# The last expert step of a mixture of experts is added to the tokens by a selection matrix on TensorE

## What was changed

Step 18 (`LAST`) is not scattered to `yscratch` any more in the usual case; a branch for unusually full experts still does it. Instead, a matrix for each token tile, `lateT`, holds a token's weight where a row of step 18 belongs to it; VectorE makes the five matrices during steps 0 to 4 and TensorE turns them in steps 6 and 7. `late_results` multiplies `ye` of step 18 by them into PSUM. The loads of `got` wait for the scatters of steps 0 to 17, are all issued by SyncE, and `got[1]` lies in another buffer. The weights of the loaded rows are zero where a token's row is one of step 18 (`mix_got`), and ahead of step 3's gather zero rows are scattered to step 18's places in `yscratch`. In step 18 TensorE runs `downs(17)` before `gates_ups(18)`. At the end, only tile 1 takes its loaded rows on TensorE; tiles 0, 2, 3 and QT take them on VectorE, all four before the first `final`; tiles 0, 2 and QT then add `late_results` from PSUM on VectorE (`last_added`), and to tile 3's `late_results` TensorE adds `h`.

```diff
...
-        got = [cut(0, NT, D, base=k1), cut(0, NT, D)]
+        got = [cut(0, NT, D, base=k1), cut(0, NT, D, base=mg_flat)]
...
-        LAST_TILES = list(range(NT))
-        FINALS = [0, 2, 1, 3, QT]
-        ON_PE, SUMS = (1, 3), (0, 2, QT)
+        LAST = NUSUAL - 1
+        LAST_TILES = [0, 1, 2, 3, QT]
+        FINALS = [1, 0, 2, QT, 3]
+        ON_PE, WITH_H, SUMS = (1,), (3,), (0, 2, 3, QT)
+        IN_PSUM = ON_PE + WITH_H
+        ADDED = [i for i in FINALS if i not in IN_PSUM]
+        LATE_AT = {6: (0, 1, 2), 7: (3, QT)}
         HALVES = [slice(0, D // 2), slice(D // 2, D)]
+        SUM_AT = {1: slot(J_MOE + 4 * LAST), 0: slot(J_MOE + 4 * LAST + 1), 2: slot(J_MOE + 4 * LAST + 2),
+                  3: slot(J_MOE + 4 * LAST + 3), QT: slot(J_MOE + 4 * LAST + 1)}
 
         def summed(i):
-            return ps[:, ON_PE.index(i), :]
+            return SUM_AT[i][0:TS[i], :]
+
+        def late_by_token(i):
+            return lateT[:, i * P:(i + 1) * P]
+
+        def late_turn(p, n):
+            return slot(J_MOE + 4 * p + 1)[:, 640 + n * P:640 + (n + 1) * P]
...
-                sp.wait_ge(s_ye[s], 16 * ((NUSUAL + 1 - s) // 2))
+                sp.wait_ge(s_ye[s], 16 * ((LAST + 1 - s) // 2))
             with sp.If(more < NE):
                 for s in range(2):
                     sp.wait_ge(s_ye[s], 16 * ((NPAIR + 1 - s) // 2))
             for i in LAST_TILES:
-                sp.dma_start(got[0][0:TS[i], i, :], a["yscratch"][i * P:i * P + TS[i], :]).then_inc(s_got[i], 16)
+                for x in range(2):
+                    sp.dma_start(got[x][0:TS[i], i, :], a["yscratch"][x * T + i * P:x * T + i * P + TS[i], :]).then_inc(s_got[i], 16)
...
+            def scatter(p, src):
+                return pool.indirect_dma_start(a["yscratch"][0:2 * T, :], bass.IndirectOffsetOnAxis(ap=slots_of[:, 1, blocks_of(p):blocks_of(p) + 1], axis=0), src, None,
+                                               bounds_check=2 * T - 1, oob_is_err=False)
+
+            def nothing_at_last():
+                scatter(LAST, xe[3]).then_inc(s_xe[3], 16)
+                pool.wait_ge(s_xe[3], 16)
+
             def rows_out(p):
                 result_of(pool, J_MOE + 4 * p + 2, J_MOE + 4 * p + 3)
-                pool.indirect_dma_start(a["yscratch"][0:2 * T, :], bass.IndirectOffsetOnAxis(ap=slots_of[:, 1, blocks_of(p):blocks_of(p) + 1], axis=0), ye[p % 2], None,
-                                        bounds_check=2 * T - 1, oob_is_err=False).then_inc(s_ye[p % 2], 16)
+                scatter(p, ye[p % 2]).then_inc(s_ye[p % 2], 16)
 
             def rows_of(p0, p1):
                 for p in range(p0, min(p0 + 4, p1)):
                     if p >= 4:
                         take(pool, J_MOE + 4 * (p - 4))
+                    if p == 3:
+                        nothing_at_last()
                     rows_in(p)
                 for p in range(p0, p1):
                     if p + 4 < p1:
                         take(pool, J_MOE + 4 * p)
                         rows_in(p + 4)
-                    rows_out(p)
+                    if p != LAST:
+                        rows_out(p)
 
             rows_of(0, NUSUAL)
             pool.wait_ge(s_eid, 2)
             more = more_blocks(pool)
             with pool.If(more < NE):
+                rows_out(LAST)
...
             more = more_blocks(act)
-            for s in range(2):
-                act.wait_ge(s_ye[s], 16 * ((NUSUAL + 1 - s) // 2))
             with act.If(more < NE):
                 experts(NUSUAL, NPAIR)
-                for s in range(2):
-                    act.wait_ge(s_ye[s], 16 * ((NPAIR + 1 - s) // 2))
-            for i in LAST_TILES:
-                act.dma_start(got[1][0:TS[i], i, :], a["yscratch"][T + i * P:T + i * P + TS[i], :]).then_inc(s_got[i], 16)
             for n, i in enumerate(FINALS):
                 r = on(h, i)
-                if i in ON_PE:
-                    act.wait_ge(s_added, ON_PE.index(i) + 1)
+                if i in IN_PSUM:
+                    act.wait_ge(s_added, n + 1)
                 else:
-                    act.wait_ge(s_hy, SUMS.index(i) + 1)
-                nc.scalar.activation(got[0][r, i, :], summed(i) if i in ON_PE else h[r, i, :], ACT.Square, accum_out=ss[r, 2, i:i + 1]).then_inc(s_sq, 1)
+                    act.wait_ge(s_hy, len(SUMS) + ADDED.index(i) + 1)
+                nc.scalar.activation(got[0][r, i, :], summed(i) if i in IN_PSUM else h[r, i, :], ACT.Square, accum_out=ss[r, 2, i:i + 1]).then_inc(s_sq, 1)
...
+            def late_weights():
+
+                both = mix[:, :, :].rearrange("p n t -> p (n t)")
+                st.do(V.tensor_scalar(late[:, :], late_at[:, :], 0.0, None, ALU.is_lt))
+                st.do(V.scalar_tensor_tensor(late[:, :], late_at[:, :], float(P), late[:, :], ALU.is_ge, ALU.add))
+                st.do(V.tensor_tensor(mix_got[:, :, :].rearrange("p n t -> p (n t)"), both, late[:, :], ALU.mult))
+                for n, i in enumerate(ON_PE):
+                    for x in range(2):
+                        V.tensor_scalar(diag[n][x], ident[:, :], mix_got[:, x, i:i + 1], None, ALU.mult).then_inc(s_diag, 1)
+
+            def late_rows(i):
+                r, m = on(h, i), late_by_token(i)
+                st.do(V.tensor_scalar(late_one[r, :], row_128[r, :], late_at[r, NT + i:NT + i + 1], mix[r, 1, i:i + 1], ALU.is_equal, ALU.mult))
+                st.do(V.tensor_scalar(m[r, :], row_128[r, :], late_at[r, i:i + 1], mix[r, 0, i:i + 1], ALU.is_equal, ALU.mult))
+                st.do(V.tensor_tensor(m[r, :], m[r, :], late_one[r, :], ALU.add))
...
-                give(V.tensor_copy(hidT[s], slot(j + 1)[:, 512:512 + P]), j + 1)
+                last = V.tensor_copy(hidT[s], slot(j + 1)[:, 512:512 + P])
+                for n, i in enumerate(LATE_AT.get(p, ())):
+                    last = V.tensor_copy(late_by_token(i)[:, 0:TS[i]], late_turn(p, n)[:, 0:TS[i]])
+                give(last, j + 1)
...
+                    if p == 0:
+                        late_weights()
+                    if p < NT:
+                        late_rows(p)
...
-                st.do(V.scalar_tensor_tensor(h[r, i, :], got[0][r, i, :], mix[r, 0, i:i + 1], h[r, i, :], ALU.mult, ALU.add))
-                V.scalar_tensor_tensor(h[r, i, :], got[1][r, i, :], mix[r, 1, i:i + 1], h[r, i, :], ALU.mult, ALU.add).then_inc(s_hy, 1)
-
-            rows_added(0)
+                st.do(V.scalar_tensor_tensor(h[r, i, :], got[0][r, i, :], mix_got[r, 0, i:i + 1], h[r, i, :], ALU.mult, ALU.add))
+                V.scalar_tensor_tensor(h[r, i, :], got[1][r, i, :], mix_got[r, 1, i:i + 1], h[r, i, :], ALU.mult, ALU.add).then_inc(s_hy, 1)
+
+            def last_added(i):
+                r = on(h, i)
+                dve.wait_ge(s_hy, SUMS.index(i) + 1)
+                dve.wait_ge(s_added, FINALS.index(i) + 1)
+                V.tensor_tensor(h[r, i, :], h[r, i, :], summed(i), ALU.add).then_inc(s_hy, 1)
+
+            for i in SUMS:
+                rows_added(i)
+            last_added(FINALS[1])
             final(0)
-            rows_added(2)
-            rows_added(QT)
-            for n in range(1, NT):
+            last_added(FINALS[2])
+            final(1)
+            last_added(FINALS[3])
+            for n in range(2, NT):
                 final(n)
...
-                pe.wait_ge(s_xe[p % 4], 16 * (p // 4 + 1))
+                pe.wait_ge(s_xe[p % 4], 16 * (p // 4 + 1 + (p % 4 == 3)))
...
             def hidden(p):
                 pe.wait_ge(s_hid, p + 1)
+                for n, i in enumerate(LATE_AT.get(p, ())):
+                    tr(late_turn(p, n)[:, 0:TS[i]], late_by_token(i)[on(h, i), :], ident[on(h, i), on(h, i)])
                 tr(slot(J_MOE + 4 * p + 1)[:, 512:512 + P], hid[p % 2], ident[:, :]).then_inc(s_hidT, 1)
...
+                    if p == LAST:
+                        downs(p - 1)
                     gates_ups(p)
-                    if p > p0:
+                    if p == LAST:
+                        residual(ON_PE[0])
+                    if p > p0 and p != LAST:
                         downs(p - 1)
                     hidden(p)
                     if p + 2 < p1:
                         turn(p + 2)
                 downs(p1 - 1)
 
+            def residual(i, start=True):
+                for c in HALVES:
+                    last = mm(summed(i)[:, c], ident[on(h, i), on(h, i)], h[on(h, i), i, c], start=start, stop=not start, skip_group_check=True)
+                return last
+
             experts(0, NUSUAL)
             pe.wait_ge(s_eid, 2)
             more = more_blocks(pe)
-            last = J_MOE + 4 * (NUSUAL - 1)
+            last = J_MOE + 4 * LAST
             result_of(pe, last, last + 1, last + 2, last + 3)
             with pe.If(more < NE):
                 experts(NUSUAL, NPAIR)
                 last = J_MOE + 4 * (NPAIR - 1)
                 result_of(pe, last, last + 1, last + 2, last + 3)
-
-            for s in range(2):
```

(56 more changed lines are left out.)

## What the kernel has to compute

```python
def hier_moe(xn, w_rg, b_rg, w_re, b_re, w_gate, w_up, w_down):
    ...
    top_v, top_i = lax.top_k(le_g, TOP_K_IN_GROUP)             # 2 experts a token
    w_tok = jax.nn.softmax(top_v, axis=-1) * jnp.take_along_axis(p_grp, g_star[:, None], axis=1)
    eid = g_star[:, None] * EXP_PER_GROUP + top_i
    comb = jnp.sum(jax.nn.one_hot(eid, N_EXPERTS, dtype=jnp.float32) * w_tok[..., None], axis=1)
    hid = jax.nn.silu(jnp.einsum('nd,edf->nef', xf, w_gate)) * jnp.einsum('nd,edf->nef', xf, w_up)
    y = jnp.einsum('nef,efd->nd', hid * comb[..., None].astype(hid.dtype), w_down)
    return y.reshape(shp)
...
h_p = h_p + hier_moe(rms_norm(h_p, g_ffn[l]), *moe_w)          # the same for h_s
y_prompt = rms_norm(h_p, g_final)                              # the same for y_sample
```

## Baseline

| | before |
|---|---|
| time of the profiled execution, us | 829.77 |
| its span, us | 828.0 |
| mean granted TensorE clock | 0.983 of full speed |
| TensorE busy, us (share of the span) | 774.4 (94%) |
| VectorE busy, us | 375.8 (45%) |
| ScalarE busy, us | 220.5 (27%) |
| GpSimd busy, us | 166.9 (20%) |
| read from HBM / written, MB | 132.00 / 21.14 |

### Profiler output for the unedited kernel

How to read it: one execution, slowest core, us unless ns; L and a number is a source line. 1 busy time by engine, 2 the same in 40 slices (tenths; PEclk the granted TensorE clock), 3 DMA queues, 4 the chain that set the end, 5 groups by cost and what they waited for, 6 DMA issues and landing times.

```text
span 828.0 us, 11541 instructions
## 1 busy us (share of the span) xinstructions
PE 774.4 (94%) x4479; PEld 541.6 (65%) x4479; DVE 375.8 (45%) x799; ACT 220.5 (27%) x480; POOL 166.9 (20%) x270
## 2 busy tenths in 40 slices
PE   5999999997999999999999999999999899998763
PEld 3657778876766667777767777774456855555431
DVE  2201899999778880111006552231227632222106
ACT  3000324252256662233125640000001112221113
POOL 2338447100200006000005420002000213222010
PEclk9999999998999999999999999999999999999889
DMA  9676445130270005152214529703105999999847
GB/s 314 166 15 189 140 102 159 45 112 1 68 277 2 2 2 180 51 179 76 77 51 132 177 89 297 288 1 115 51 26 208 385 386 413 406 405 395 322 149 263
DMA packets 87505, 138.98 MB, mean 168 GB/s; under 512 B 25493, under 2 KB 60465, under 8 KB 86287
## 3 DMA queue, kind: packets, MB, share of 16 engines
q1 hardware_dynamic: 71439, 101.41, 35.7%
q0 software_dynamic: 11392, 32.71, 13.3%
q10 hardware_dynamic: 4616, 4.08, 1.6%
HBM read 132.00 MB, written 21.14 MB: 185 GB/s over the span
## 4 chain that ended last, share of the span: by engine, by line
PE 79%; DMA 8%; DVE 7%; issue 4%; SPq 1%; ACT 1%; ACTq 0%; POOL 0%; DVEq 0%; POOLq 0%
PE ps L1914 17%; PE ps L2099 15%; PE ps L2357 7%; PE ps L2435 6%; PE ps L1938 5%; PE ps L2012 4%; PE ps L2451 3%; DMA mgT<-w_up 2%; PE ps L2142 2%; PE ps L2117 2%; DVE cv L1399 2%; PE ps L2130 2%; DMA arena<-w_up 2%; DMA arena<-yscratch 2%; PE ps L2425 1%
## 5 line engine op out<-in xcount | busy, mean ns | idle before, releaser
L2099 PE MATMUL ps<-xT,keep 128*128 128x288 f32 x512 | 126.9, 408 | 0.8 <-ACT h L1210 0.5
L2099 PEld LDWEIGHTS ps<-xT,keep 128*128 128x128 f32 x512 | 96.7, 190 | 27.2 <-ACT h L1210 0.9
L1914 PE MATMUL ps<-xT,arena 128*128 128x288 f32 x384 | 95.4, 408 | 0.6 <-DVE keep L1492 0.6
L1914 PEld LDWEIGHTS ps<-xT,arena 128*128 128x128 f32 x384 | 72.3, 190 | 20.0 <-issue 0.8
L1399 DVE SCALAR_TENSOR_TENSOR cv<-keep,cv 128x512 f32<-128x512 f32 x120 | 83.7, 749 | 1.4
L2357 PE MATMUL ps<-arena,xT 128*128 128x512 f32 x128 | 55.4, 592 | 0.0
L2435 PE MATMUL ps<-keep,mgT 128*64 128x256 f32 x224 | 42.9, 396 | 2.1 <-DMA mgT<-w_up 2.1
L1938 PE MATMUL ps<-mgT,xT 128*128 128x512 f32 (+1 forms) x128 | 44.4, 507 | 0.0
L2357 PEld LDWEIGHTS ps<-arena,xT 128*128 128x128 f32 x128 | 24.2, 190 | 29.2 <-issue 29.1
L842 ACT ACTIVATE mgT<-ps 64x512 f32<-64x512 f32 x56 | 33.1, 591 | 32.3 <-PE ps L1992 31.7
L1280 ACT ACTIVATE keep<-h 128x1024 f32<-128x1024 f32 (+1 forms) x5 | 5.3, 1057 | 130.1 <-DVE h L1705 121.5
(11 more groups left out here) (409 smaller groups left out, 1337.7 us busy)
## 6 DMA issues: line engine op xcount, KB each, us to landing
arena<-w_down SPq DMA_DIRECT2D x19, 512.0 KB, 16.7
keep<-w_in SPq DMA_DIRECT2D x16, 512.0 KB, 3.9
arena<-w_gate SPq DMA_DIRECT2D x15, 512.0 KB, 8.6
arena<-w_up SPq DMA_DIRECT2D x15, 512.0 KB, 12.2
keep<-w_gate SPq DMA_DIRECT2D x14, 512.0 KB, 11.5
keep<-w_up SPq DMA_DIRECT2D x14, 512.0 KB, 17.0
h<-x_prompt SPq DMA_DIRECT2D x8, 512.0 KB, 5.2
arena<-w_in SPq DMA_DIRECT2D x8, 512.0 KB, 8.0
```

The lines of the kernel that those rows point to most:

```text
L1914: last = mm(tokens(j)[:, b, :], weights(k), halves(x[:, k, :])[:, b, :], start=k == 0, stop=k == n_k - 1)
L2099: last = mm(out[:, 0:half], wmg[n // 2 % 3][:, k, :], xT[:, k, (n % 2) * half:(n % 2 + 1) * half], start=k == 0, stop=k == KD - 1, skip_gr ...
```

## Expected

Bound by the weight stream until 787.9 us, then a chain of step 18, scatter, loads and VectorE's adding and scaling. Sum -2.3 + 5.8 + 0.4, about 3.9 us slower: 835.7 us, range 831.8 to 838.6.

## On the chip

Change in run time: +1.2%.

The changed kernel took 843.09 us (median of four runs, 841.63 to 843.30) against 831.99 us (830.76 to 834.29): a ratio of 1.0124, 95% interval 1.0101 to 1.0146. It is 11 us slower, and the prediction, 835.7 us with a range to 838.6, had the direction and missed the size.

What follows compares the result with a forecast made beforehand.

Steps and rivals of the forecast that it cites:

- VectorE's tail: After the last row addition on VectorE: three additions from PSUM at 1.28 us, five scalings of 1.4, small waits, 11.4 us.
- the loads start 2.3 us sooner: Before the first load: step 18's scatter leaves the chain; loads at 798.2 us at the earliest, 799.3 taken, against 801.65.
- ScalarE copies step 17's result only behind the silu of step 18: Ahead of the loads: silu 0.3 us, two copies about 1.3, issue about 0.8, scatter 4.0.
- the row additions end about 18 us after the first load: On VectorE: four tiles of 2.6 us added first, third and fourth queued, ending about 18 us after the loads began.
- the zero scatter costs little: During the weight stream, which is saturated: the zero scatter adds perhaps 0.5 us.
- TensorE's products run beside: At the end, behind the loads: the products on TensorE run beside VectorE's additions and scalings; no time was added for them.

## Review

### Why the prediction was wrong

**The main cause** of the 11 us is the stretch between the first load of the loaded rows and the last scaling. It took 34.1 us in the changed kernel's trace and 23.6 us in that of the kernel before: 5.8 us more behind the last row addition, where VectorE now also adds the products of step 18 and does one scaling that had stood ahead of it, and 4.7 us more ahead of it, where the rows came later and one tile more had to be added. The gain that should have stood against it, loads that start sooner, did not come: 27.2 us from the issue of the last weights to the first load, against 26.9.

**Right: slower, and for the reason of VectorE's tail.** It was forecast that three additions from PSUM and five scalings behind the last row addition take 11.4 us. Measured were 11.5 us, against 5.7 us before. With the three additions made ahead of the loaded rows it was 7.1 us. With only tile 3's rows moved to VectorE and all rows added before the first scaling, in the kernel before, it was 7.1 us too, and the time rose by the ratio 1.0042 (1.0022 to 1.0061), from 831.91 to 835.84 us.

**Wrong: the loads start 2.3 us sooner.** The step was that taking the last scatter out of the chain brings 3.4 us, and that running step 17's down products ahead of the last gates costs perhaps 1.1 of them. They cost all of it. The down weights of step 17 are issued behind the last up weights, so TensorE, which before waited 2.3 us for the up weights, now waited 4.35 us for the down weights. Its granted clock, 1.00 from 785 to 790 us, was 0.73 on the mean from 790 to 795 us, a stretch that holds the end of that wait and most of the down products, and their eight matmul instructions took 3.4 us instead of 1.9, all ahead of the gates. With that order alone put back the kernel took 839.93 us instead of 843.09, and the first load came 25.1 us after the issue of the last weights instead of 27.2. That ScalarE copies step 17's result only behind the silu of step 18 was read rightly: silu at 799.06, copies at 799.23 us.

On the clock: TensorE stood idle for 11.5 us until tile 1's rows came, and its granted clock, 1.00 at the start of that wait, was 0.50 from 806 us on, its lower level of 1.2 GHz. The next four matmul instructions took 3.75 us. In the kernel before, other products had kept TensorE busy for 6.4 us of its wait for these rows, the granted clock had risen from 0.50 to 1.00 by the time they came, and the same four took 1.96 us. The Trainium skill ("TensorE: Matmul & The Clock Gate", "Part 1: The HAM clock gate") says that the throttled state is the default and that activity releases it; the trace agrees. Here it cost no time: tile 1's sum was ready at 822.6 us, and VectorE was busy with rows until 827.3 us.

**Wrong: the row additions end about 18 us after the first load.** They ended 22.6 us after it, the largest miss. The step priced VectorE's additions (four tiles of 2.6 us, the last two queued) and let the rows land at the pace of before. The pricing was off by at most 1 us: with tile 3's rows on VectorE and the order of the changed kernel, but the loads of before, the additions ended after 18.9 us. The pace was wrong. Tile 3's rows were taken up 17.5 us after the first load, where TensorE had taken them up after 13.5 us before; and with tile 3's rows back on TensorE the additions still ended after 21.3 us, since QT's rows, the last, were only taken up after 18.8 us (15.3 before).

One engine issues all ten loads, from 804.70 to 811.40 us, the last of them 6.1 us after the first, and that one landed 12.5 us after its issue. Before, two engines issued five each within 2.9 us, and the last landed 13.0 us after its issue. With the loads issued from two engines in the changed kernel, tile 3's rows were there after 15.9 us, though the time stayed at 843.43 us. With one issuing engine and the old order of step 18 they were there after 16.6 us, so the issuing accounts for 0.7 to 1.6 us of the 4.0. The remaining 2 us and more of the later landing were not explained. The Trainium skill ("DMA: Bandwidth & Descriptors", "Issuing engines are not separate DMA queues") says that issuing from several engines saves only the sequencer's time to start the transfers; the unchanged time agrees with it.

**Right, as far as it can be seen: the zero scatter costs little.** 0.5 us were allowed, of which 0.4 stand in the sum. GpSimd waited 10 us for it, but with that wait taken away the kernel took 842.20 us, and the scatter put alone into the kernel before gave a ratio of 1.0012 (0.9998 to 1.0026). The last weights were issued 2.7 us later in the changed kernel's trace than in that of before; a kernel that had nothing of the change but VectorE's order and tile 3's rows at the end issued them 3.6 us later, so that difference need not come from the change.

**Half right: TensorE's products run beside.** In the changed kernel they end the chain with 0.7 us of VectorE waiting for tile 3's root. As soon as VectorE is relieved they come forward: with tile 3's rows back on TensorE the kernel still took 842.68 us, and VectorE waited 2.5 us for the last root. With the products of step 18 added ahead of the loaded rows, VectorE took up the first rows 12.9 us after the first load, though they were there after about 5 to 7 us in the other traces.

The sum was -2.3 + 5.8 + 0.4, and its 5.8 were 0.1 ahead of the last row addition and 5.7 behind it. Measured in the traces it was +0.3 for the way to the loads, 4.7 ahead of the last row addition (about 1.3 for tile 3's rows on VectorE, the rest later landing) and 5.8 behind it (additions from PSUM 3.5, one scaling more 1.4, and waits). So the part behind the last row addition was sized rightly; missing were 2.6 us ahead of the loads and 4.6 us between the loads and the last row addition. With the matrix kept and order, issue, tile 3 and additions all put back or moved, the kernel took 837.00 us, a ratio of 1.0057 (1.0039 to 1.0076): the loads then started 3.2 us sooner than in the kernel before, and 28.8 us passed to the last scaling.

### What to carry to other kernels

Taking a transfer out of the final chain pays only if what replaces it does not stand in the same tail: price every operation behind the last arrival, on each engine in its own order, and ask which of them could be done while the data are on the way. When a block of work is moved ahead on an engine, look up when its own operands land, since the new order waits for the latest of both, and an engine that waits may come back slower. Compare traces by stretches between common marks, here the issue of the last weights, the first load and the last scaling, before giving a shift of the start of a stage to the change.

### What the runs showed of the hardware that was not expected

- TensorE began the first products behind the expert steps 4.5 to 4.7 us after it was free (805.43 and 809.46 us in the two kernels where they wait for no load), and the profile names no releaser. Between them lie only register loads, waits that had ended by 0.7 us into the gap, and a branch. In the kernel before, the wait for the scatter lies over this stretch. In both gaps one transfer of 0.02 MB ran on the queue that the profile calls instruction; that it held TensorE is not shown, and the cause was not tried.
- Four matmul instructions of 128 by 512 took 1.9 us at a granted clock of 1.00 and 3.75 us at 0.50, and which of the two a stretch got differed between kernels of the same code at that place: after a wait of 3.1 us for up weights in both, the 32 instructions of the last gates took 3.7 us in one and 5.1 in the other.
- The medians of the kernel before on the chips used lay between 831.9 and 833.3 us, and its runs spread over 829.7 to 835.0 us, so effects of 1 to 2 us could be read in stretches of a trace and not in times.
